# A transposed copy of the input, loaded in pieces between half loads of weights

### Which function is being tuned?

```python
x = ...                                   # [1, 256, 2048]
h = rmsnorm(x, norm_mix[l])               # x * rsqrt(mean(x*x) + EPS) * gain, per row
proj = h @ w_in[l]                        # 2048 x 8704
qa, ka, va, qb, kb, vb, ga, gb = jnp.split(proj, split_points, axis=-1)
...                                       # rope, window attention, neighbourhood attention,
x = x + merged @ w_out[l]                 # gates, two branch products
h2 = rmsnorm(x, norm_ffn[l]); u = h2 @ w_up[l]
...                                       # convolution over rows, silu gate
x = x + (jax.nn.silu(gate) * val) @ w_down[l]
```

### What was edited?

The host passes `x` a second time, transposed (`x_t`, 2048 x 256). It is loaded in eight pieces of 256 KiB (in rows of 1 KiB), and loads 0 to 3 of weights are cut into eight halves of 512 KiB; pieces and halves alternate. The original `x` (2 MiB, one transfer), `ident` and all of `params` but its first 64 columns come behind them. ScalarE and VectorE make `ha` straight from `x_t`, in eight parts of two groups; the transposes of the input, and the wait for `ident` ahead of them, are gone. The split of step 0 is done in two halves, and TensorE starts on the first. ScalarE runs a small activation ahead of everything. The sums of squares move behind the splits number 8 to 11 of ScalarE's loop, into the second block, and the copy of the first block out behind the split number 13. The order of the transfers from the small tables on, with the eight transfers of the bias table ahead of load 4, stays as it was.

```diff
-T_MIX1, T_MERGE, T_FFN1, T_MIX2, T_RETO, T_MLP2 = 0, 8, 16, 24, 32, 36
+T_MERGE, T_FFN1, T_MIX2, T_RETO, T_MLP2 = 0, 8, 16, 24, 28
...
-        for c in range(4):
-            cols = slice(c * COLS, (c + 1) * COLS)
-            sp.dma_start(x_rows[:, :, cols], x_view[:, :, cols]).then_inc(x_in[c], 16)
-            if c == 0:
-                sp.dma_start(ident[:], a["ident"]).then_inc(sem["ident_in"], 16)
-                sp.dma_start(par[:], a["params"]).then_inc(sem["par_in"], 16)
-            weight_load(c, 0, w_in[:, 4 * c:4 * c + 4, 0:COLS])
+        xt_view = a["x_t"].rearrange("(k p) t -> p k t", p=P)
+
+        def x_piece(f):
+            sp.dma_start(x_t[:, 2 * f:2 * f + 2, :], xt_view[:, 2 * f:2 * f + 2, :]).then_inc(x_in[f], 16)
+
+        def first_load(q):
+
+            done = raw_in[q // 2] if q % 2 else raw_first[q // 2]
+            sp.dma_start(raw[q // 2][:, 2 * (q % 2):2 * (q % 2) + 2, :], w_in[:, 2 * q:2 * q + 2, 0:COLS]
+                         ).then_inc(done, 16)
+
+        sp.dma_start(par[:, 0:Q_BQ], a["params"][:, 0:Q_BQ]).then_inc(sem["par_in"], 16)
+        for q in range(8):
+            x_piece(q)
+            first_load(q)
+        sp.dma_start(x_rows[:], x_view).then_inc(sem["x_rows_in"], 16)
+        sp.dma_start(ident[:], a["ident"]).then_inc(sem["ident_in"], 16)
+        sp.dma_start(par[:, Q_BQ:Q_COLS], a["params"][:, Q_BQ:Q_COLS]).then_inc(sem["par_rest"], 16)
...
+        def input_hi(f):
+
+            act.wait_ge(x_in[f], 16)
+            for k in (2 * f, 2 * f + 1):
+                ins = act.activation(ha[:, k, 0, :], x_t[:, k, :], ACT.Copy,
+                                     scale=par[:, Q_GAIN["mix1"] + k:Q_GAIN["mix1"] + k + 1])
+            ins.then_inc(sem["xt_hi"], 1)
+
+        act.wait_ge(sem["consts_set"], 1)
+        act.activation(squares[:, 0:32], neghalf[:], ACT.Copy).then_inc(sem["act_warm"], 1)
+        act.wait_ge(sem["act_warm"], 1)
         act.wait_ge(sem["par_in"], 16)
-        group_hi(ha, T_MIX1, 0, "mix1")
-        ahead(-3)
+        input_hi(0)
+        act.wait_ge(raw_first[0], 16)
+        act.activation(wh[0][:, 0, :], raw[0][:, 0, :], ACT.Copy).then_inc(sem["hi_first"], 1)
+        act.activation(wh[0][:, 1, :], raw[0][:, 1, :], ACT.Copy).then_inc(hi_done, 1)
+        input_hi(1)
         ahead(-2)
-        group_hi(ha, T_MIX1, 1, "mix1")
+        input_hi(2)
         ahead(-1)
-        for j in range(8):
-            ahead(S_IN1 + j)
-            if j in (0, 2):
-                group_hi(ha, T_MIX1, 2 + j // 2, "mix1")
-            if 2 <= j < 6:
-                act.wait_ge(x_in[j - 2], 16)
-                sum_squares(0, x_rows, j - 2)
-        act.wait_ge(sem["norm_rs"], 1)
-        copy_rows(proj, 0)(0, R_IN1, S_IN1 + 8, 0, 0)
-        row_blocks(S_IN1 + 8, R_IN1 + 1, IN1_BLOCKS - 1, 8, copy_rows(proj, 0, 1))
+        for s in range(16):
+            if s < 5:
+                input_hi(3 + s)
+            ahead(S_IN1 + s)
+            if 8 <= s < 12:
+                act.wait_ge(sem["x_rows_in"], 16)
+                sum_squares(0, x_rows, s - 8)
+            if s == 13:
+                act.wait_ge(sem["norm_rs"], 1)
+                copy_rows(proj, 0)(0, R_IN1, S_IN1 + 8, 0, 0)
+            if s == 15:
+                copy_rows(proj, 0)(1, R_IN1 + 1, S_IN1 + 16, 0, 0)
+        row_blocks(S_IN1 + 16, R_IN1 + 2, IN1_BLOCKS - 2, 8, copy_rows(proj, 0, 2))
...
+        def input_lo(f):
+
+            dve.wait_ge(sem["xt_hi"], f + 1)
+            for k in (2 * f, 2 * f + 1):
+                col = Q_GAIN["mix1"] + k
+                ins = dve.scalar_tensor_tensor(ha[:, k, 1, :], x_t[:, k, :], par[:, col:col + 1],
+                                               ha[:, k, 0, :].bitcast(F32), ALU.mult, ALU.subtract)
+            ins.then_inc(sem["xt_lo"], 1)
...
-        pe.wait_ge(sem["ident_in"], 16)
-        pe.wait_ge(x_in[0], 16)
-        x_group(T_MIX1, 0)
+
         pe.wait_ge(row_free, R_IN1 + 1)
         for j in range(8):
-            pe.wait_ge(sem["tr_lo"], T_MIX1 + j + 1)
+            pe.wait_ge(sem["xt_lo"], j + 1)
             rows_step(S_IN1 + j, 0, 0, ha, (2 * j, 2 * j + 1), R_IN1, j == 0, j == 7)
-            if j in (0, 2, 4):
-                pe.wait_ge(x_in[j // 2 + 1], 16)
-                x_group(T_MIX1, j // 2 + 1)
         row_blocks(S_IN1 + 8, R_IN1 + 1, IN1_BLOCKS - 1, 8, ha)
+        pe.wait_ge(sem["ident_in"], 16)
...
+    arrays["x_t"] = np.ascontiguousarray(inputs["x"][0].T)
```

More of the change, by code:

```diff
@@ L230, in build @@
     gates = at("gates", [P, GATE_BLOCKS, NT, COLS], 148)
+    x_t = at("x_t", [P, KC, SEQ], 148)
     rot_a = at("rot_a", [P, 2, NT, HD], 180)
@@ L332, in build @@
     names = """
-      par_in ident_in cos1_in sin1_in again_in band_in near_in sink_in xre_in
+      par_in par_rest x_rows_in xt_hi xt_lo ident_in hi_first lo_first cos1_in sin1_in again_in band_in near_in sink_in xre_in
       hi_done lo_done mm_done row_free chan_free
-      act_chain dve_chain pool_chain pe_chain consts_set
+      act_chain dve_chain pool_chain pe_chain consts_set act_warm
       norm_ss norm_rs tr_full tr_hi tr_lo diag_ok rstd_row_mm rstd_row_ok gained
@@ L352, in build @@
     t5_bias_in = [nc.alloc_semaphore(f"t5_bias_in{i}") for i in range(2)]
-    x_in = [nc.alloc_semaphore(f"x_in{i}") for i in range(4)]
+    x_in = [nc.alloc_semaphore(f"x_in{i}") for i in range(8)]
+    raw_first = [nc.alloc_semaphore(f"raw_first{i}") for i in range(RAW_SLOTS)]
     w1_in = [nc.alloc_semaphore(f"w1_in{i}") for i in range(2)]
@@ L641, in ahead @@
             q = step + AHEAD
-            act.wait_ge(raw_in[q // 2 % RAW_SLOTS], 16 * (q // 8 + 1) + 16 * m * i)
+            if q < 8 and q % 2 == 0:
+                act.wait_ge(raw_first[q // 2], 16)
+            else:
+                act.wait_ge(raw_in[q // 2 % RAW_SLOTS], 16 * (q // 8 + 1) + 16 * m * i)
             if q >= SPLIT_SLOTS:
@@ L784, in _ @@
         act.wait_ge(sem["sink_in"], 16)
+        act.wait_ge(sem["par_rest"], 16)
         for s in range(8 * GATE_BLOCKS):
@@ L1196, in _ @@
         dve.wait_ge(sem["par_in"], 16)
-        group_lo(ha, T_MIX1, 0, "mix1")
-        ahead(-3)
+        def input_lo(f):
[5 more added lines that the diff above has]
+            ins.then_inc(sem["xt_lo"], 1)
+        input_lo(0)
+        dve.wait_ge(sem["hi_first"], 1)
+        dve.tensor_tensor(wl[0][:, 0, :], raw[0][:, 0, :], wh[0][:, 0, :].bitcast(F32), ALU.subtract
+                          ).then_inc(sem["lo_first"], 1)
+        dve.wait_ge(hi_done, 1)
+        dve.tensor_tensor(wl[0][:, 1, :], raw[0][:, 1, :], wh[0][:, 1, :].bitcast(F32), ALU.subtract
+                          ).then_inc(lo_done, 1)
+        input_lo(1)
         ahead(-2)
-        group_lo(ha, T_MIX1, 1, "mix1")
+        input_lo(2)
         ahead(-1)
         for s in range(8 * IN1_BLOCKS):
+            if s < 5:
+                input_lo(3 + s)
             ahead(S_IN1 + s)
-            if s in (0, 2):
-                group_lo(ha, T_MIX1, 2 + s // 2, "mix1")
             if s == 10:
@@ L1230, in _ @@
         dve.wait_ge(sem["band_in"], 16)
+        dve.wait_ge(sem["par_rest"], 16)
         for s in range(8 * GATE_BLOCKS):
@@ L1605, in rows_step @@
         def rows_step(q, i, m, src, chunks, g, first, last):
-            pe.wait_ge(lo_done, q + 1 + 8 * m * i)
+            if q == 0:
+                pe.wait_ge(sem["lo_first"], 1)
+            else:
+                pe.wait_ge(lo_done, q + 1 + 8 * m * i)
             s = q % SPLIT_SLOTS
             for c in range(2):
+                if q == 0 and c == 1:
+                    pe.wait_ge(lo_done, 1)
                 for t in range(NT):
```

### What does the profiler show before the change?

How to read it: one execution, slowest core, us unless ns; L and a number is a source line. 1 busy time by engine, 2 the same in 40 slices (tenths; PEclk the granted TensorE clock), 3 DMA queues, 4 the chain that set the end, 5 groups by cost and what they waited for, 6 DMA issues and landing times.

```text
span 2552.4 us, 32803 instructions
## 1 busy us (share of the span) xinstructions
PE 2512.8 (98%) x12468; PEld 2116.3 (83%) x12468; DVE 1519.9 (60%) x1755; ACT 1222.2 (48%) x1556; POOL 49.7 (2%) x71
## 2 busy tenths in 40 slices
PE   7999999999999999999999999999899999999997
PEld 6888888888888888888887887788788888888886
DVE  4665655655767566756764347655565565564565
ACT  5444556545655355534554344444544444443443
POOL 0100100000000000000000000000000000000000
PEclk9999999999999999999999999999999999999999
DMA  7665455655555555555557455555455556565563
GB/s 257 197 194 171 155 170 159 223 190 182 187 192 183 196 186 193 179 199 185 193 182 238 135 181 162 163 169 174 148 179 196 191 188 195 185 193 191 193 200 114
DMA packets 249935, 470.11 MB, mean 184 GB/s; under 512 B 22320, under 2 KB 25648, under 8 KB 249184
## 3 DMA queue, kind: packets, MB, share of 16 engines
q1 hardware_dynamic: 249824, 468.58, 56.4%
HBM read 466.42 MB, written 2.13 MB: 184 GB/s over the span
## 4 chain that ended last, share of the span: by engine, by line
PE 96%; DVE 1%; ACT 1%; DMA 1%; issue 0%; SPq 0%; POOL 0%; POOLq 0%; DVEq 0%; ACTq 0%
PE psum L1651 22%; PE psum L1614 19%; PE psum L1616 19%; PE psum L1615 19%; PE psum L1657 11%; PE psum L1754 1%; PE psum L1739 1%; PE psum L1675 1%; DVE wl L1062 1%; PE psum L1928 1%; PE psum L1724 1%; DMA decay<-in_decay 0%; ACT wh L645 0%; DMA raw<-in_w_in 0%; ACT squares L687 0%
## 5 line engine op out<-in xcount | busy, mean ns | idle before, releaser
L1062 DVE TENSOR_TENSOR wl<-raw,wh 128x1024 fp32r<-128x1024 f32 x856 | 1048.9, 1226 | 941.4 <-ACT wh L645 935.0
L645 ACT ACTIVATE wh<-raw 128x1024 fp32r<-128x1024 f32 x856 | 904.2, 1058 | 1029.2 <-PE psum L1616 612.9
L1614 PE MATMUL psum<-wh,ha 128*128 128x512 f32 x1728 | 694.2, 402 | 9.3 <-DVE wl L1062 8.9
L1616 PE MATMUL psum<-wh,ha 128*128 128x512 f32 x1728 | 676.0, 391 | 0.0
L1615 PE MATMUL psum<-wl,ha 128*128 128x512 f32 x1728 | 674.2, 390 | 0.0
L1614 PEld LDWEIGHTS psum<-wh,ha 128*128 128x128 f32 x1728 | 325.6, 188 | 76.2 <-issue 11.1
L1616 PEld LDWEIGHTS psum<-wh,ha 128*128 128x128 f32 x1728 | 325.1, 188 | 70.3
L1651 PE MATMUL psum<-ha,wh 128*128 128x512 f32 x1408 | 381.0, 394 | 0.0
L1615 PEld LDWEIGHTS psum<-wl,ha 128*128 128x128 f32 x1728 | 325.9, 189 | 65.1
L1651 PE MATMUL psum<-hb,wh 128*128 128x512 f32 x1024 | 279.0, 396 | 0.0
L1651 PEld LDWEIGHTS psum<-ha,wh 128*128 128x128 f32 x1408 | 242.2, 189 | 33.9
(11 more groups left out here) (207 smaller groups left out, 1236.6 us busy)
## 6 DMA issues: line engine op xcount, KB each, us to landing
raw<-in_w_up SPq DMA_DIRECT2D x152, 1024.0 KB, 5.0
raw<-in_w_in SPq DMA_DIRECT2D x120, 1024.0 KB, 5.1
raw<-in_w_down SPq DMA_DIRECT2D x108, 1024.0 KB, 5.0
raw<-in_w_out SPq DMA_DIRECT2D x32, 1024.0 KB, 5.0
raw<-in_w_branch_a SPq DMA_DIRECT2D x8, 1024.0 KB, 5.0
raw<-in_w_branch_b SPq DMA_DIRECT2D x8, 1024.0 KB, 5.0
x_rows<-in_x SPq DMA_DIRECT2D x4, 512.0 KB, 10.1
bias<-in_b_rpb SPq DMA_DIRECT2D x32, 64.0 KB, 6.8
```

What stands on the lines that cost most here:

```text
L645: act.activation(wh[q % SPLIT_SLOTS][:], raw[q // 2 % RAW_SLOTS][:, 2 * (q % 2):2 * (q % 2) + 2, :], ACT.Copy).then_inc(hi_done, 1)
L1062: dve.tensor_tensor(wl[q % SPLIT_SLOTS][:], raw[q // 2 % RAW_SLOTS][:, 2 * (q % 2):2 * (q % 2) + 2, :], wh[q % SPLIT_SLOTS][:].bitcast(F32 ...
L1614: pe.matmul(acc, hi, wh[s][:, c, :], start=first and c == 0, stop=False)
L1616: ins = pe.matmul(acc, lo, wh[s][:, c, :], start=False, stop=last and c == 1)
```

### What were the times without the change?

| | |
|---|---|
| median of 3 runs | 2552.87 us (2552.1 to 2554.91) |
| the profiled execution's own time | 2554.16 us |
| its span, first to last instruction | 2552.4 us |
| TensorE busy | 2512.8 us, 98% |
| VectorE, ScalarE busy | 1519.9 us (60%), 1222.2 us (48%) |
| moved from and to HBM | 470.11 MB, 184 GB/s on average |

### Did it help?

The kernel needs nearly the same time, 0.22% more.

The changed kernel takes 2560.3 us (median of 19 runs, 2556.52 to 2561.88), the kernel before 2553.35 us in the same session (19 runs): the ratio is 1.0022, with a 95% interval of 1.0016 to 1.0029. It is slower by 5.7 us by the ratio, 7.0 by the medians; the interval is 4.1 to 7.4 us. The profiled execution of the changed kernel took 2559.18 us, its span is 2557.4, 5.0 longer than before.

What follows compares the result with a forecast made beforehand. TensorE, busy 2512.8 of 2552.4 us, was taken to bound the kernel, with step 8 waiting for load 4 behind the bias. Load +3.4 and cold restart +2.05 gave +5.5, 2558.4 us, range 2553.7 to 2562.0.

Steps and rivals of the forecast that it cites:

- Where the change ends its effect: Start of step 8, at 43.48 us before: it waits for load 4, which had two microseconds of slack.
- rival A: At step 8: the gain comes through, 12.1 us, 2540.8 us, if load 4 lands by 28.9 us; chance 0.06.
- The front of the block: Steps 0 to 7: first multiplication at 7.5 us, no gaps, block end at 31.4 us, 12.1 us sooner.
- rival E: At step 0: small first transfers are slow, early start not had, no effect on the time; within the forecast's 0.76.
- The queue: Ahead of load 4: x_t adds 5.4 us, bias takes 12.1 us; load 4 lands at 44.4, step 8 3.4 us later.
- rival B: Bias transfers ahead of load 4 drain at their best pace or faster: +2.2 us down to about 0; chance 0.08.
- The restart: At step 8, after 15.5 us idle: TensorE restarts at the low clock, charged at 2.05 us.
- Rival C: In the gap ahead of step 8: the clock doesn't fall, +3.4 us, 2556.3 us; chance 0.05.
- The sums of squares: In the second block: hidden on ScalarE, cost 0; if cover failed, a 2 to 3 us wait before step 16.
- D: Before step 16: a wait for roots or copy besides the late load, 2 to 3 us more, 2561 us; chance 0.05.
- The sum: At step 8: +3.4 for the late load and +2.05 for the restart, +5.5 us in all; 2558.4 us.
- The range: Whole kernel: +0.8 us (bias draining faster) to +9.1 us (slow bias and a later wait), 2553.7 to 2562.0 us.

Runs made afterwards that it cites:

- experiment 6: Changed kernel with loads 4 and 5 right behind the first halves, ahead of x_rows, and the eight bias transfers behind the fourth and sixth block: 2540.81 us, ratio 0.9949.
- experiment 7: Changed kernel with the alternation undone, all eight pieces of transposed input ahead of the eight half loads of weights: 2559.22 us, ratio 1.002.
- experiment 8: The version of experiment 6 with the alternation undone, all pieces of transposed input first: 2546.16 us, ratio 0.9969.
- experiment 4: Changed kernel with 72 unused products behind step 7, keeping TensorE busy in the wait for load 4: 2557.04 us, ratio 1.0014.
- experiment 5: Changed kernel with the x_rows transfer (2 MiB) moved behind load 5, the eight bias transfers left ahead of load 4: 2553.76 us, ratio 1.0000.
- experiment 9: Kernel before with only the sums of squares moved behind splits 8 to 11 and the first block's copy out behind split 13: 2551.34 us, ratio 0.9989.
- experiment 1: Changed kernel with the first eight bias transfers moved behind the loads of the fourth and sixth block, four at each: 2544.2 us, ratio 0.9961.
- experiment 2: Kernel before with the eight bias transfers moved behind the loads of the fourth and sixth block, four at each: 2553.05 us, ratio 0.9997.
- experiment 10: Changed kernel with the first eight bias transfers reading pieces of the same size and number from far addresses in w_in: 2548.44 us, ratio 0.9978.
- experiment 3: Changed kernel with only the second four of the eight bias transfers moved behind the fourth block: 2551.88 us, ratio 0.9995.

### Why was the prediction right, point by point?

Forecast were 2558.4 us and a range of 2553.7 to 2562.0; measured were 2560.3. The mechanism holds, and one term of its sum was mis-sized.

- **Where the change ends its effect.** Step 8 and load 4, as forecast; rival A (the gain comes through) needed the load by 28.9 us, and it landed at 46.8.
- **The front of the block.** First multiplication at 7.81 us (7.5 forecast), no gap until the last of step 7, 12.09 us sooner than before (12.1). Here two small errors offset each other: the start was 0.3 late, and the low clock cost 1.8 and not 2.05 (step 0 took from 7.81 to 12.36 us, a step at the high clock 2.73). Experiment 6 shows the same start turned into time, and experiments 7 and 8 that it counts for nothing or in full, depending on step 8. This was rival E, folded into the forecast.
- **The queue.** The bytes shifted the sink table by 4.5 us, not 5.4. The bias then took 15.5 us, not the 12.1 of before: this term was mis-sized, by 3.4 us, and it went past my upper end (15.0). So rival B, a bias that drains faster when more of it is queued, had the sign wrong. Load 4 came at 46.8, not 44.4. That the queue works off what was issued first is true of when the loads land, not of all the bytes (258 GB/s from 35 to 45 us, above). In three executions with the bias starting at 29 us it took 14.2 to 15.5 (the changed kernel, experiments 4 and 7), in three starting at 24 us 12.1 to 12.3 (before, experiments 5 and 9). Why it takes longer there stays open; no run tells it apart.
- **The restart.** 1.63 us of step 8, charged at 2.05, and experiment 4 takes 1.5 of it away. Rival C is out.
- **The sums of squares.** Hidden, as costed: TensorE doesn't wait before step 16, so D is out. By themselves they were worth 1.4 us of the 12.
- **The sum.** By step 9 the changed kernel is 53.57 - 46.20 = 7.4 us behind, where the forecast was 5.5: the load cost 2.3 more, the clock 0.4 less. In the timed runs it is 5.7 to 7.0. The spans of the two profiled executions differ by only 5.0, and that the changed one took 2559.18 us, where 2559.7 had been forecast for it, is luck: 2.4 us that the kernel before loses late in its trace are missing from the trace of after. At 1467 us, behind a series of multiplications of 15 columns, the trace of before has a stretch at the low clock, which costs 1.6 us, and at 1511 a wait of 1.0, of which 0.2 is left in after. The stretch of before:

```profile
1467.50:1470.50 3.00, 3.00 (x8) 2.32 (x7) 0.00 (x0) 0.00 (x0) 0.00 (x0) 0.50 0.89 332
```

Such a stretch follows this series in seven of the twelve traces (before and experiments 1, 2, 4, 6, 9 and 10), where it costs 1.6 us or, in 9 and 10, 3.2, and in none of the other five. What decides it stays open. The timed executions fit it: the nineteen of the changed kernel have a granted clock of 0.991 to 0.993 over the whole span, the six at 0.993 take 2556.5 to 2559.2 us, among them the profiled one, and the others 2559.0 to 2561.9. So a difference of one to three microseconds between whole times, as in experiments 3, 4, 5, 8 and 9, is read from the starts of the steps first.

- **The range.** Its ends aren't quite what their reasons give: the middle of rival B is +1.1 us, not +0.8, and the upper end of the bias with rival D comes to more than 10, not 9.1. The result lies inside either way.
- **The granted-clock column.** I wrote that it says 1.00 in the slow start too. It does there, but in the rows above it says 0.50 at the restart and at 1467 us. The distances between starts say the same in all three places, 0.427 us, and are the safer thing to read.

### What carries over to other kernels?

A transfer that nobody waits for can still be what the next stage waits for: read the time to landing of every load behind it in the same queue, and the slack that the slow stage before gives it. A stage made faster uses that slack up, so put the loads of the next stage ahead of whatever isn't needed yet in the same change (experiment 6). And where a start is advanced, look for the first later point that waits for something the advance doesn't move; if that comes no sooner, the advance is worth nothing (experiment 7).

### What did the runs show of the hardware that I had not expected?

- Eight transfers of 64 KiB, 2048 pieces of 256 bytes out of one small table, land 12.1 to 15.5 us behind the transfer ahead of them, and the load behind them 2.4 to 2.6 us later still; the same number of pieces from far addresses takes 1.4 us behind the last table (experiment 10).
- Bytes of later loads pass meanwhile: 258 GB/s from 35 to 45 us in the changed kernel, 2.6 MB, with load 4 of 1.05 MB not landed before 46.8.
- A series of some thirty multiplications of 15 columns in 3.5 us was followed by a stretch of TensorE at the low clock (granted clock 0.50 from 1467.5 to 1470.5 us, above) in seven of twelve traces, and by none in the other five.
